# The own rows' square root and normalisation, taken from the scans to the group norm of a hybrid encoder layer

### What is the reference?

```python
h = layer_norm(x, ln_in_g, ln_in_b)            # (x - mean) * rsqrt(var + eps) * g + b
p = h @ w_in
o_rw  = rwkv7_mixer(...)                       # two scans, then a group norm, bonus and gate
o_na  = neighbourhood_attention(...)           # 4 heads
o_mla = mla_attention(...)                     # 8 heads
mix = concatenate([o_rw, o_na, o_mla], -1) @ w_out
h = layer_norm(ALPHA * h + mix, ln1_g, ln1_b)
ff = (silu(h @ w_gate) * (h @ w_up)) @ w_down
return layer_norm(ALPHA * h + ff, ln2_g, ln2_b)
```

### What was edited?

Behind the job `("NC", 4)` VectorE still takes the statistics of the own rows. The square root is moved to ScalarE's place just before the group norm's own square root. VectorE's reciprocal is moved behind the group norm, and subtraction of the mean and the scaling by the reciprocal are put into the multiplication and the addition there, so that the separate normalising pass is gone.

```diff
@@ block.scalar
                 else:
                     scan((kind, n))
-                if (kind, n) == OWN_NORM_AT:
-                    deviation(9)
+            deviation(9)
             act.wait_ge(*normed.at("gn"))
             act.activation(gn_s[:, 16:20], gn_s[:, 12:16], ACT.Sqrt, bias=eps_gn, scale=1.0 / 64).then_inc(*sd_ready.mark("gn"))
@@ block.vector, behind ("NC", 4)
                     own()
                     v.bn_aggr(mv[:, 9, :], bn[:, 8, :]).then_inc(*normed.mark("var", 9))
-                    v.wait_ge(*sd_ready.at(9))
-                    v.reciprocal(rs[:, 9:10], sd[:, 9:10]).then_inc(*dve_own.mark())
-                    own()
-                    v.tensor_scalar(h_own, h_own, mv[:, 9, 0:1], rs[:, 9:10], ALU.subtract, ALU.mult).then_inc(*dve_own.mark())
@@ block.vector, behind the group norm
             v.wait_ge(rows_in, 32)
-            v.tensor_tensor(h_own, h_own, h_rows[0], ALU.mult).then_inc(*dve_own.mark())
+            v.wait_ge(*normed.at("var", 9))
+            v.wait_ge(*sd_ready.at(9))
+            v.reciprocal(rs[:, 9:10], sd[:, 9:10]).then_inc(*dve_own.mark())
+            v.scalar_tensor_tensor(out=h_own, in0=h_own, scalar=mv[:, 9, 0:1], in1=h_rows[0], op0=ALU.subtract,
+                                   op1=ALU.mult).then_inc(*dve_own.mark())
             own()
-            v.tensor_tensor(h_own, h_own, h_rows[1], ALU.add).then_inc(*resid_ready.mark())
+            v.scalar_tensor_tensor(out=h_own, in0=h_own, scalar=rs[:, 9:10], in1=h_rows[1], op0=ALU.mult,
+                                   op1=ALU.add).then_inc(*resid_ready.mark())
```

### Where does the old version spend its time?

How to read it: one execution, slowest core, us unless ns; L and a number is a source line. 1 busy time by engine, 2 the same in 40 slices (tenths; PEclk the granted TensorE clock), 3 DMA queues, 4 the chain that set the end, 5 groups by cost and what they waited for, 6 DMA issues and landing times.

```text
span 617.9 us, 8876 instructions; the slowest of 8 cores (608.6 to 617.9 us)
## 1 busy us (share of the span) xinstructions
PE 546.5 (88%) x2918; PEld 405.7 (66%) x2918; DVE 316.6 (51%) x821; ACT 163.7 (26%) x382; POOL 79.7 (13%) x80
## 2 busy tenths in 40 slices
PE   0589999899998888998799899979987699999994
PEld 0587666658776777877688788758983344444461
DVE  5724333499785767666775786777614500000003
ACT  2722222412623223352433332431022110000001
POOL 1000000010341520241112041132100000000000
PEclk9989999999996799999997999988998899999999
DMA  8939211104105000260000000000206999999800
GB/s 249 329 106 317 89 34 35 53 33 136 36 1 189 0 2 1 68 189 1 2 1 0 3 1 2 0 2 3 102 2 191 317 319 318 327 315 325 268 0 34
DMA packets 25882, 67.94 MB, mean 110 GB/s; under 512 B 1824, under 2 KB 4256, under 8 KB 25712
## 3 DMA queue, kind: packets, MB, share of 16 engines
q1 hardware_dynamic: 25840, 67.39, 34.2%
HBM read 66.86 MB, written 0.52 MB: 109 GB/s over the span
## 4 chain that ended last, share of the span: by engine, by line
PE 74%; DVE 13%; issue 6%; ACT 5%; DMA 1%; DVEq 0%; ACTq 0%; SPq 0%
PE psum L1295 18%; PE psum L1598 13%; PE psum L1422 12%; PE psum L1584 6%; PE psum L1430 3%; DVE arena L1132 3%; PE psum L1359 3%; PE psum L1334 2%; PE psum L1538 2%; PE psum L1257 2%; PE psum L1445 2%; PE psum L1346 1%; PE psum L1272 1%; DMA arena<-in_x 1%; DVE arena L1094 1%
## 5 line engine op out<-in xcount | busy, mean ns | idle before, releaser
L1295 PE MATMUL psum<-arena 128*128 128x130 f32 (+3 forms) x624 | 133.6, 376 | 1.4 <-DVE arena L855 1.4
L1422 PE MATMUL psum<-arena 128*128 128x128 f32 (+2 forms) x864 | 115.3, 285 | 16.0 <-DVE arena L1132 7.8
L1422 PEld LDWEIGHTS psum<-arena 128*128 128x128 f32 (+1 forms) x864 | 105.5, 196 | 29.6 <-issue 27.6
L1295 PEld LDWEIGHTS psum<-arena 128*128 128x128 f32 x624 | 99.7, 194 | 33.5 <-issue 1.4
L1598 PE MATMUL psum<-arena 128*128 128x512 f32 (+1 forms) x192 | 79.9, 572 | 1.7 <-DVE arena L1217 1.7
L550 POOL TENSOR_TENSOR arena<-arena,consts 128x512 f32<-128x512 f32 x45 | 57.1, 1273 | 188.5 <-PE psum L1422 126.0
L1598 PEld LDWEIGHTS psum<-arena 128*128 128x128 f32 x192 | 36.9, 195 | 40.7 <-issue 39.9
L1132 DVE STREAM_TRANSPOSE arena<-arena 32x128 f32<-32x128 f32 x180 | 54.5, 303 | 6.7
L1227 DVE TENSOR_TENSOR arena<-psum,arena 128x512 f32<-128x512 f32 (+1 forms) x6 | 3.9, 647 | 102.6 <-PE psum L1598 102.6
L641 ACT ACTIVATE arena<-psum 128x130 f32<-128x130 f32 (+3 forms) x39 | 13.1, 376 | 101.6 <-PE psum L1295 101.6
L1584 PE MATMUL psum<-arena 128*128 128x512 f32 x88 | 38.8, 593 | 0.8 <-ACT arena L783 0.8
(11 more groups left out here) (244 smaller groups left out, 673.5 us busy)
## 6 DMA issues: line engine op xcount, KB each, us to landing
arena<-in_w_in SPq DMA_DIRECT2D x25, 512.0 KB, 5.7
arena<-in_w_down SPq DMA_DIRECT2D x22, 512.0 KB, 15.2
arena<-in_w_gate SPq DMA_DIRECT2D x5, 2048.0 KB, 20.2
arena<-in_w_up SPq DMA_DIRECT2D x5, 2048.0 KB, 24.7
arena<-in_x SPq DMA_DIRECT2D x8, 512.0 KB, 9.1
arena<-in_w_out SPq DMA_DIRECT2D x8, 512.0 KB, 9.0
arena<-in_rows SPq DMA_DIRECT2D x6, 512.0 KB, 14.7
arena<-in_lora SPq DMA_DIRECT2D x9, 256.0 KB, 7.2
```

The lines of the kernel that those rows point to most:

```text
L1295: mm = pe.matmul(psum[:, 3 * (n % 2) + g, 0:cols], w_ring[n % RING][:, k, :], hT[:, k, first:first + cols], start=(k == 0), stop=(k == KT ...
L1422: mm = pe.matmul(b[0:cols, width * h:width * h + width], left(h), right(h), start=True, stop=True)
```

### What were the times without the change?

| | before |
|---|---|
| time, median of 3 runs | 617.93 us (615.54 to 620.64) |
| the profiled execution's own time | 619.47 us |
| its span on the slowest core (core 3) | 617.9 us |
| spans of the other cores | 608.6 to 617.0 us |
| mean granted TensorE clock, core 3 / core 5 | 0.954 / 0.970 |
| busy on core 3: PE / DVE / ACT / POOL | 546.5 / 316.6 / 163.7 / 79.7 us |
| chain that ended last: PE / DVE / issue / ACT / DMA | 74 / 13 / 6 / 5 / 1 % |

### What was predicted before the run?

Bound during the scans: the in-order hand-over between TensorE, ScalarE and VectorE. 3.5 us at the stall and 0.2 us at the end, together 3.7 us, gave 613.8 us, between 609.5 and 618.0; within 1% had 0.67.

### Did it help?

Faster: a run takes 0.57% less time than it did.

| | before | changed |
|---|---|---|
| median of 12 runs each | 621.46 us | 617.28 us (612.11 to 618.87) |
| ratio, changed to before | | 0.9943, 95% interval 0.9922 to 0.9965 |
| profiled execution: own time, span | 619.47, 617.9 us | 617.00, 615.3 us |
| busy on core 3, PE / DVE / ACT / POOL | 546.5 / 316.6 / 163.7 / 79.7 us | 548.2 / 315.0 / 160.9 / 79.8 us |
| chain that ended last, PE / DVE / issue / ACT | 74 / 13 / 6 / 5 % | 73 / 14 / 6 / 5 % |

The nine later runs of the kernel before lay mostly above the first three, and two of them (656.39 and 702.29 us) were disturbed; the ratio leaves those out. It says 0.57% faster, 3.5 us, between 2.2 and 4.8.

The account below looks back on a forecast made before the run.

Parts of the forecast that it names:

- 3.5 us on the path at the stall: At ScalarE's square root of the own rows: TensorE gains up to 3.8 us idle, 1.8 us low clock; VectorE's chain about 3.
- its scan operation starts 2.8 us earlier: VectorE's scan operation, at 308.59 before, can start where the own rows' statistics end, near 305.8.
- 0.2 us at the end: At the group norm: the table load no longer waits 0.46 us for the sums, less an extra root of about 0.3.
- the dearer affine pair: Own rows' multiplication and addition, dearer by a reciprocal, end at 473.07 while the output projection still runs at 477.25: no cost.
- Together 3.7 us: Sum of 3.5 us at ScalarE's stall in the scans and 0.2 us at the group norm's table load.
- What follows is tied to the end of the scans and moves along: Work behind the scans was to shift earlier with them; the slowest of eight cores perhaps a little more than 3.7 us.
- the way to the other side: Moved hand-overs of the scans meet two new stalls with low clock behind them, 5.6 us each, ending near 625 us.

### Why was the prediction right on the path and wrong on the time?

The main cause of the gain is shown. Behind one job of the scans ScalarE stood in its order for the own rows' statistics, then loaded a table and took a root, while the copy that TensorE needed stood behind it, and TensorE idled 3.84 us. With ScalarE's root alone put back into the changed kernel, the stretch of TensorE's order around this stall took 11.24 to 11.67 us again, against 8.13 us without it and 11.23 to 11.74 us before. The table load was 1.28 us in every trace; the Trainium skill, "ScalarE: Activation LUTs", section "What ACT_TABLE_LOAD costs", gives about 1283 ns for the load, and the trace agrees. Of the drain of about 1380 ns that it counts on top the trace shows nothing: in the kernel before, the exponential behind the second load started 1.31 us after the copy ahead of that load had ended.

Point by point:

- *3.5 us on the path at the stall: 3.8 us of idle and up to 1.8 us of low clock, less what VectorE's chain gives back, about 3 at least.* Right in mechanism and nearly in size: 3.1 to 3.6 us by core. On core 3 TensorE reached the sixteen matmuls behind the stall 4.0 us earlier, the clock gave 1.6 us on them (3.62 to 2.00 us), and 1.77 us and then 0.44 us went back as waits for VectorE. With the statistics moved to the end as well, the wait of 1.77 us was gone and the stretch fell from 8.13 to 6.33 us.
- *VectorE loses a reciprocal and a pass, and its scan operation starts 2.8 us earlier.* Right, by 2.8 us against the matmuls ahead of the stall. But the pass is not worth only the 0.81 us that it took before. Put back alone, with its reciprocal, it cost 2.4 us, as it then ran into a GpSimd operation (1.58 us) and TensorE's longer wait brought the low clock. Either part alone brings back most of the old time, so the two mask each other and both had to go.
- *0.2 us at the end, and the dearer affine pair costs nothing.* Right: 0.26 us, a wait of 0.46 us less 0.20 us for the extra root, and the pair ended 5 us before the output projection's last matmuls began.
- *Together 3.7 us.* One term was missing, which the sum put at nothing: 1.43 us on every core some 30 us behind the stall. There a gap of 0.35 us in VectorE's issue, which came and went with four instructions ahead of it, had pushed a copy under a GpSimd operation, so that it took 1.30 us in place of 0.21 us. With four instructions on one column put back into the changed kernel the 1.43 us were lost again. The Trainium skill, "Advanced Engine Details and Errata", section "Mode Summary", says that VectorE's second port is shared with GpSimd, and that GpSimd instructions and VectorE instructions in a two-port mode block each other; the trace agrees, with 1.30 and 1.58 us for a copy and a pass that take 0.21 and 0.81 us alone, though no run here shows which mode they are in. The gap goes with a transfer of instructions: one of 8 KB starts when VectorE is at its 830th to 835th recorded instruction in every kernel and on every core, and only with the four instructions does the copy stand close enough ahead of it, 0.57 to 0.86 us, to show the gap. That the fetching makes the gap fits this, but no run shows it by itself. "Runtime: NRT & Kernel Launch" of the Trainium skill, section "Instruction fetch mechanics", says that an engine refills its instructions in blocks of 16 KiB, 256 instructions; in the traces VectorE's come in 8 KB, one per about 120 to 140 recorded instructions.
- *What follows is tied to the end of the scans and moves along; the slowest of eight cores may shift a little more.* This step failed. The steps add up to 3.2 + 1.43 + 0.26 = 4.9 us, just above the 2.2 to 4.8 us of the measured ratio: the slowest core shifted less, not more. Over 23 runs of the kernel before, taken with the experiments, and the twelve of the changed one, the mean of all cores' spans fell from 613.3 to 608.9 us, that of the slowest only from 618.9 to 615.3 us, and that of the fastest from 609.6 to 603.0 us. The slowest core's mean granted clock was 0.9540 before and 0.9528 after, so it spent as large a share of its time at the lower level although the stall's share was gone. In the two profiled executions this lay outside the three steps: core 3, the slowest in both, gained 4.9 us in them, lost 1.0 us ahead of the stall, where both kernels do the same, gained 1.1 us between the second step and the end of the scans, and lost 2.4 us from the output projection on (granted clock 0.96 before, 0.94 after). That makes the 2.6 us between its spans of 617.9 and 615.3 us. Other cores lost or gained 3.2 us behind the stall with a stretch at the lower level that came or went (three lost, one gained), so the low clock behind moved hand-overs that the forecast named as the way to the other side did occur, but not on all cores. Why the slowest core kept less than the mean is not shown beyond that.
- *613.8 us.* The other miss, and the larger one in the number: the forecast was counted down from the 617.93 us of three runs (615.54 to 620.64). Twelve runs of the same kernel have a median of 621.46 us, 3.5 us higher. The gain of 3.5 us by the ratio is close to the 3.7 us of the sum, but by luck: the 1.43 us that the sum lacked and the 1.4 us that the slowest core did not keep cancel. The time, 617.28 us, lies 3.5 us above the forecast, as much as the starting level was too low.

### What carries over to other kernels?

An engine that waits in a fixed order costs its neighbours the wait and all that stands in series with it; look at what is queued behind the wait, and subtract the slack of the next chain (here 1.77 us behind VectorE) before pricing it. Parts of one change on two engines can mask each other: price each alone and both together. When the metric is the slowest of several cores, a gain that is the same on every core can reach it in part only, here 3.6 us against 4.4 us in the mean, as the cores' share of time at the lower clock differs from core to core and from run to run (mean granted clocks of 0.951 to 0.978 in the twelve runs of the changed kernel). And a level from three runs that lie 5 us apart is too thin to subtract a few microseconds from.

### What did the runs show of the hardware that was not expected?

- VectorE's copies and passes from SBUF to SBUF that began just behind the start of a GpSimd operation of 1.27 us ended only after it: 1.30 us for a copy of 32x128 (0.21 us alone), 1.58 us for a pass of 128x1024 (0.81 us). In the changed kernel two transposes ran beside GpSimd in 0.62 us, as long as without it, and a copy out of PSUM in 0.28 us.
- The number of instructions ahead, not their time, decided on a gap of 0.35 us in VectorE's order: it was there on all eight cores, ahead of the same copy, in the kernel before and in the two with the same number of instructions put back (a pass, or operations on one column), and in none of the five others, the changed kernel among them. A transfer of 8 KB of instructions starts at the same count, VectorE's 830th to 835th recorded instruction, in all eight kernels; that it makes the gap is not shown.
- After the stall of 3.8 us all eight cores had matmuls at the lower clock level, 1.2 GHz; after 2.43 us of idle, with ScalarE's wait put back alone, three of eight had, and the stretch from the matmuls ahead of the stall to those behind it took 9.71 or 10.96 us there, against 8.94 us on the other five.
- Two table loads with a root, 2.8 us of ScalarE, cost nothing where each fell into slack.
